# More coupled pieces in the value stages, and the first two couples' weight sums on GpSimd

## The edit

The second half of a value stage has 4 plain pieces, then 12 couples with 3 plain pieces after each, in place of 5, 9 couples with 4 between, and more plain ones at the end. The three weight sums of couples 0 and 1 are made by GpSimd, inside its loop over the quadruples of the first half (after quadruples 14 and 20), and no longer by VectorE. VectorE's sums of activations stay, in another order. The combination of the couples' banks comes after the last plain piece's preparation, ScalarE rounds the first piece of the second half before it waits for the gates, and the tables of the last mixer are loaded after its first three weight pieces.

```diff
@@ -36,9 +36,11 @@
 PIECE = 1024
 PARTS = 2
 UP = 2.0 ** 14
-HEAD, COUPLED, BETWEEN, TAIL = 5, 9, 4, 5
+HEAD, COUPLED, BETWEEN, TAIL = 4, 12, 3, 0
 DIRECT = HEAD + COUPLED * BETWEEN + TAIL
 CB = 512
+EARLY_SUMS = ("t13", "t2", "t4", "s1", "s3", "s2", "s4")
+SUMS = ("t13", "s1", "t2", "s3", "s2", "t4", "s4")
 
 
 CONV_CH, CONV_W = 512, 31
@@ -361,9 +363,22 @@
 
             return g["pair_low"], (4 * COUPLED + 4) * layer + count
 
-        def pair_summed(layer, s, count):
-
-            return g["pair_summed"], 7 * (COUPLED * layer + s) + count
+        def sums_done(layer, s, sum_at):
+
+            place = EARLY_SUMS.index(sum_at) if s < 2 else SUMS.index(sum_at)
+            at = (3 * s + place if place < 3 else 6 + 4 * s + place - 3) if s < 2 else 7 * s + place
+            return g["pair_summed"], 7 * COUPLED * layer + at + 1
+
+        def couple_blocks(s):
+
+            raw, out, row = pair_raw[s % 2], pair_sum[s % 3], couple_row(s) * T
+            b21, b22, b11, b12 = (raw[:, j * CB:(j + 1) * CB] for j in range(4))
+            t13, t1, t2, t4 = b3(out[:, 0:2 * CB], 2), out[:, CB:2 * CB], out[:, 2 * CB:3 * CB], out[:, 3 * CB:4 * CB]
+            b12_twice = b12.rearrange("p (o n) -> p o n", o=1).to_broadcast([P, 2, CB])
+            a11, a21, a12, a22 = (big[:, row + j * P:row + (j + 1) * P] for j in range(4))
+            s2, s1, s4 = (act_sum[s % 2][:, j * P:(j + 1) * P] for j in range(3))
+            return {"t13": (t13, b12_twice, b3(raw[:, CB:3 * CB], 2)), "t2": (t2, b22, t1), "t4": (t4, b21, t2),
+                    "s1": (s1, a21, a22), "s3": (a21, a21, a11), "s2": (s2, s1, a11), "s4": (s4, a12, s2)}
 
         def unit_bank(u):
             return bank[u % UNITS]
...
@@ -494,7 +509,7 @@
                     stream(name, array, count, (lambda: first_pairs(int(name[1]))) if name in ("v0", "v1") else None)
                 if name == "ev_in_d":
                     sp.dma_start(keysb, a["keys0"]).then_inc(g["keys_loaded"], 16)
-                if name == "v1b":
+                if name == "sb_in":
                     sp.wait_ge(*pair_free(1, COUPLED - 1))
                     sp.dma_start(s_ws, a["sb_ws"]).then_inc(g["sb_tables_loaded"], 16)
                     sp.dma_start(s_bs, a["sb_bs"]).then_inc(g["sb_tables_loaded"], 16)
@@ -588,6 +603,17 @@
                 sums = e_conv[:, first * T:4 * T]
                 pool.tensor_tensor(sums, sums, tap_products[w % TAP_SLOTS][:, (first - 2) * T:2 * T], ALU.add).then_inc(g["tap_added"], 1)
 
+            def early_weight_sums(layer, s):
+
+                blocks = couple_blocks(s)
+                pool.wait_ge(g["pieces_used"], starts[f"v{layer}"] + 24 + 8 * s)
+                pool.wait_ge(*pair_arrived(layer, s))
+                pool.tensor_tensor(*blocks["t13"], ALU.subtract).then_inc(g["pair_summed"], 1)
+                pool.wait_ge(*sums_done(layer, s, "t13"))
+                pool.tensor_tensor(*blocks["t2"], ALU.subtract).then_inc(g["pair_summed"], 1)
+                pool.wait_ge(*sums_done(layer, s, "t2"))
+                pool.tensor_tensor(*blocks["t4"], ALU.subtract).then_inc(g["pair_summed"], 1)
+
             for layer in range(2):
                 pool.wait_ge(g["x_lo_done"], (4, 12)[layer])
                 lows(f"u{layer}", 0, HALF)
@@ -597,9 +623,12 @@
                     loops = groups // 3 - 1
                     for m in range(3):
                         quadruple(layer, groups * half + m)
-                    with pool.Fori(0, loops) as i:
-                        for q in range(3):
-                            quadruple(layer, groups * half + 3 + q, i)
+                    for first, end in ((0, 4), (4, 6), (6, loops)):
+                        with pool.Fori(0, end - first) as i:
+                            for q in range(3):
+                                quadruple(layer, groups * half + 3 * first + 3 + q, i)
+                        if half and end < loops:
+                            early_weight_sums(layer, first // 4)
                     for m in range(3 + 3 * loops, groups):
                         quadruple(layer, groups * half + m)
 
...
@@ -1040,6 +1069,7 @@
                 for k in range(RING + BODY * loops, HALF):
                     highs(first_v + k + 1)
                     v_chunk(k)
+                highs(first_v + HALF + 1)
                 act.wait_ge(g["gated"], 64 * layer + 64)
                 for d in range(DIRECT):
                     direct_chunk(d)
@@ -1048,9 +1078,8 @@
                         if s >= 0:
                             for part in parts:
                                 pair_part(s, part)
-                    if d == DIRECT - 3:
-                        act.wait_ge(*pair_free(layer, COUPLED - 1))
-                        A(pair_ends[:, 0:CB], bank[0][:, :], ACT.Copy).then_inc(g["pair_high"], 1)
+                act.wait_ge(*pair_free(layer, COUPLED - 1))
+                A(pair_ends[:, 0:CB], bank[0][:, :], ACT.Copy).then_inc(g["pair_high"], 1)
                 n[0] += HALF + DIRECT
                 highs(n[0] + 2)
                 by_token_out()
@@ -1754,6 +1783,33 @@
                             counted(V.match_replace(row(j), at(vals, j, 0), row(j), NEG_BIG))
                         settle()
 
+            def block_sum(blocks, name):
+
+                V.tensor_tensor(*blocks[name], ALU.add if name == "s1" else ALU.subtract).then_inc(g["pair_summed"], 1)
+
+            def late_sums(layer, s):
+
+                blocks = couple_blocks(s)
+                dve.wait_ge(g["gated"], 2 * (T // GROUP_T) * (layer + 1))
+                if s < 2:
+                    dve.wait_ge(*sums_done(layer, 1, "t4"))
+                else:
+                    dve.wait_ge(*pair_arrived(layer, s))
+                    dve.wait_ge(*pair_free(layer, s - 2))
+                    block_sum(blocks, "t13")
+                block_sum(blocks, "s1")
+                if s >= 2:
+                    dve.wait_ge(*sums_done(layer, s, "t13"))
+                    block_sum(blocks, "t2")
+                dve.wait_ge(*sums_done(layer, s, "s1"))
+                block_sum(blocks, "s3")
+                block_sum(blocks, "s2")
+                if s >= 2:
+                    dve.wait_ge(*sums_done(layer, s, "t2"))
+                    block_sum(blocks, "t4")
+                dve.wait_ge(*sums_done(layer, s, "s2"))
+                block_sum(blocks, "s4")
+
             def experts(layer):
                 q_out = lambda s: b3(big[:, s * 512:(s + 1) * 512], 2)
                 raw_norm(1 + 2 * layer, 1, [("low", 2), ("low", 3), ("low", 4), ("root", 0), (q_out, 0), ("low", 5), ("h", 0)]
@@ -1934,8 +1990,13 @@
                         chunk(k0, RING + at + j, src, i)
 
                 six_of_v(0, {0: (0,)}, {1: (2,), 3: (3,)})
-                with dve.Fori(0, groups // 3 - 1) as i:
-                    six_of_v(6, {0: (1, 2), 2: (3,)}, {1: (4,), 3: (5,), 4: (6,)}, i)
+                def rounds_of_v(first, count):
+
+                    m = 3 * first
+                    with dve.Fori(0, count) as i:
+                        six_of_v(6 + 6 * first, {0: (m + 1, m + 2), 2: (m + 3,)}, {1: (m + 4,), 3: (m + 5,), 4: (m + 6,)}, i)
+
+                rounds_of_v(0, groups // 3 - 1)
                 gate(2 * groups - 4)
                 build(2 * groups - 1)
                 gate(2 * groups - 3)
@@ -1951,30 +2012,6 @@
                     low(k0 + d)
                     chunk(k0, d, lambda k, i: big[:, direct_row(k) * T:(direct_row(k) + 1) * T])
 
-                def pair_sums(s):
-
...
                 def pair_part(s, part):
 
                     b = s % 2
@@ -1989,21 +2026,19 @@
                 for d in range(DIRECT):
                     direct(d)
                     if pair_after(d + 3) >= 0:
-                        pair_sums(pair_after(d + 3))
+                        late_sums(layer, pair_after(d + 3))
                     for ahead, parts in ((2, (0,)), (1, (1,)), (0, (2, 3))):
                         s = pair_after(d + ahead)
                         if s >= 0:
                             for part in parts:
                                 pair_part(s, part)
-                    if d == DIRECT - 3:
-                        dve.wait_ge(*pair_high(layer, 4 * COUPLED + 1))
-                        step(V.tensor_tensor(e21, bank[2][:, :], e11, ALU.add))
-                        settle()
-                        step(V.tensor_tensor(e12, bank[1][:, :], e21, ALU.add))
-                    if d == DIRECT - 2:
-                        settle()
-                        step(V.tensor_tensor(e22, bank[3][:, :], e12, ALU.add))
-                        step(V.tensor_tensor(e21, bank[3][:, :], e21, ALU.add))
+                dve.wait_ge(*pair_high(layer, 4 * COUPLED + 1))
+                step(V.tensor_tensor(e21, bank[2][:, :], e11, ALU.add))
+                settle()
+                step(V.tensor_tensor(e12, bank[1][:, :], e21, ALU.add))
+                settle()
```

(8 more changed lines are left out.)

## The computation

```python
def peer_ffn(h, wq, keys, u, v):        # 16384 experts, top 16 of each of 8 heads
    ...                                 # scores, top-k: expert indices e and gates g per token
    act = gelu(h @ u[e])                # "u" stage
    return (g * act) @ v[e]             # "v" (value) stage
```

## The kernel as it stood

| | |
|---|---|
| time, median of 3 | 2190.08 us (2189.16 to 2191.22) |
| the profiled execution | 2193.5 us, span 2191.8 us |
| TensorE busy | 2177.8 us (99%) |
| VectorE, ScalarE, GpSimd busy | 1744.3 (80%), 1247.2 (57%), 721.0 us (33%) |
| chain that ended last | TensorE 92%, VectorE 5% |
| TensorE waits for VectorE's x_parts (L1381) ahead of plain pieces (L2672) | 1.4 us in 2 waits |
| second half of layer 0's value stage | about 752 to 921 us |
| the four couple transfers queued from 644.45 us: median to landing | 6.6 us |

### One profiled run, no edit

How to read it: one execution, slowest core, us unless ns; L and a number is a source line. 1 busy time by engine, 2 the same in 40 slices (tenths; PEclk the granted TensorE clock), 3 DMA queues, 4 the chain that set the end, 5 groups by cost and what they waited for, 6 DMA issues and landing times.

```text
span 2191.8 us, 42527 instructions
## 1 busy us (share of the span) xinstructions
PE 2177.8 (99%) x14176; PEld 1897.2 (87%) x14176; DVE 1744.3 (80%) x3418; ACT 1247.2 (57%) x1935; POOL 721.0 (33%) x737
## 2 busy tenths in 40 slices
PE   9999999999999999999999999999999999999999
PEld 8899888888888888888998888888888888999887
DVE  8676885888889999767678778888889987558895
ACT  6555556555444566566565565554445655566764
POOL 1505887333344100002088853324440001530000
PEclk9899999999999999999999999999999999999999
DMA  5254555555565565453545555555655545544654
GB/s 175 97 187 160 186 188 186 171 173 172 180 211 180 186 213 179 144 193 127 182 165 191 186 179 172 172 169 187 212 179 197 207 164 174 167 141 158 186 189 162
DMA packets 109833, 386.08 MB, mean 176 GB/s; under 512 B 12544, under 2 KB 15008, under 8 KB 109472
## 3 DMA queue, kind: packets, MB, share of 16 engines
q1 hardware_dynamic: 106864, 382.34, 52.5%
q10 hardware_dynamic: 2864, 2.36, 0.3%
HBM read 383.46 MB, written 1.06 MB: 175 GB/s over the span
## 4 chain that ended last, share of the span: by engine, by line
PE 92%; DVE 5%; POOL 1%; ACT 1%; issue 1%; DMA 0%; SPq 0%; ACTq 0%; DVEq 0%; POOLq 0%
PE bank L2577 24%; PE bank L2549 13%; PE bank L2629 5%; PE bank L2631 5%; PE bank L2630 5%; PE bank L2672 3%; PE bank L2673 3%; PE bank L2674 3%; PE bank L2465 3%; PE bank L2453 3%; PE bank L2457 3%; PE bank L3036 3%; PE bank L2819 1%; DVE w_lo L1374 1%; PE bank L2694 1%; PE bank L2693 1%
## 5 line engine op out<-in xcount | busy, mean ns | idle before, releaser
L666 ACT ACTIVATE w_hi<-ring 128x1024 fp32r<-128x1024 f32 x663 | 699.4, 1056 | 433.9 <-PE bank L2631 187.6
L1374 DVE TENSOR_TENSOR w_lo<-ring,w_hi 128x1024 fp32r<-128x1024 f32 x512 | 625.2, 1223 | 154.2 <-ACT w_hi L666 152.8
L2577 PE MATMUL bank<-x_parts,w_hi 128*128 128x512 f32 x2320 | 583.1, 393 | 0.3 <-ACT w_hi L666 0.3
L2577 PEld LDWEIGHTS bank<-x_parts,w_hi 128*128 128x128 f32 x2320 | 416.9, 189 | 75.0 <-issue 0.4
L550 POOL TENSOR_TENSOR w_lo<-ring,w_hi 128x1024 fp32r<-128x1024 f32 x151 | 364.2, 2418 | 268.2 <-DVE x_parts L1359 163.1
L562 POOL COPY quads<-sco 128x32 f16 (+1 forms) x256 | 227.7, 918 | 443.9 <-DVE sco L1866 443.8
L2549 PEld LDWEIGHTS bank<-x_parts,w_lo 128*128 128x128 f32 x2368 | 324.4, 190 | 24.9 <-DVE w_lo L1374 2.7
L2549 PE MATMUL bank<-x_parts,w_lo 128*128 128x256 f32 x2368 | 335.7, 283 | 0.2 <-DVE w_lo L1374 0.2
L2629 PE MATMUL bank<-w_hi,x_parts 128*128 128x512 f32 x512 | 201.7, 394 | 0.0
L2631 PE MATMUL bank<-w_lo,x_parts 128*128 128x512 f32 x512 | 199.6, 390 | 0.0
L2630 PE MATMUL bank<-w_hi,x_parts 128*128 128x512 f32 x512 | 199.1, 389 | 0.0
(11 more groups left out here) (422 smaller groups left out, 3691.9 us busy)
## 6 DMA issues: line engine op xcount, KB each, us to landing
ring<-u_dram SPq DMA_DIRECT2D x256, 512.0 KB, 3.2
ring<-v_dram SPq DMA_DIRECT2D x220, 512.0 KB, 3.2
ring<-up_dram SPq DMA_DIRECT2D x44, 512.0 KB, 3.4
big<-v_dram SPq DMA_DIRECT2D x36, 512.0 KB, 4.5
ring<-wq_dram SPq DMA_DIRECT2D x32, 512.0 KB, 4.1
ring<-sb_in_dram SPq DMA_DIRECT2D x31, 512.0 KB, 3.3
ring<-od_in_dram SPq DMA_DIRECT2D x25, 512.0 KB, 3.3
ring<-down_dram SPq DMA_DIRECT2D x22, 512.0 KB, 3.2
```

The costliest lines, as they stand in the source:

```text
L666: A(w_hi[:, k % RING, :], ring[:, k % RING, :], ACT.Copy).then_inc(g["w_hi_done"], 1)
L1374: V.tensor_tensor(w_lo[:, k % RING, :], ring[:, k % RING, :], w_hi[:, k % RING, :].bitcast(F32), ALU.subtract).then_inc(g["lo_dve"], 1)
L2577: mm(dst[:, :], hi[:, rows[c]], x_both[:, c, :], start=(c == 0), stop=False, skip_group_check=True)
```

## On the chip

Slower: a run takes 0.66% more time than it did.

The changed kernel takes 2204.38 us (median of 4, 2203.94 to 2204.87), against 2189.82 us before: a ratio of 1.0066, 95% interval 1.0054 to 1.0078, so 14.6 us slower. Its profiled execution took 2203.94 us, with a span of 2202.2 us.

The account below looks back on a forecast made before the run. TensorE was taken to bound the kernel, busy 99% of the span. Sum: 2190.1 - 4.1 (matmuls) - 1.4 (x_parts wait) + 16.8 (stalls in two layers) = 2201.4 us, range 2194 to 2206.

Parts of the forecast that it names:

- The main cause: GpSimd, before quadruples 15 and later, must sum couple 0's weights, queued at 644.45 us behind 33 ring pieces; quadruple 15 comes at 657.0.
- The stall: TensorE's gate matmuls start at 658.8 and not about 650.4: 8.4 us a layer, 16.8 us for two layers.
- landing: Couple 0's weights, queued at 644.45 us, take 4.5 us as the median, rather 5.6 in this burst; there at about 650.0.
- three sums: GpSimd's weight sums for couple 0: 2.42 us for 1024 columns and about half of that twice, 4.9 us.
- the quadruple behind them: GpSimd's quadruple 15 after the sums: two copies in 1.62 us and two short ones, 2.0 us, ready at 657.0.
- VectorE's builds: From quadruple 15 ready at 657.0, 1.7 + 0.1 us until TensorE's gate matmuls start at 658.8.
- 18 matmuls less: Value stages on TensorE: a layer goes from 741 to 732 matmuls, 18 fewer in all, 4.1 us saved.
- the x_parts wait: TensorE's 1.4 us wait for x_parts, claimed to be removed.
- the lighter start of the second half: Start of a value stage's second half, claimed to remove the 1.4 us in which TensorE waited for x_parts.
- VectorE keeps up with 12 couples: VectorE in the couples: about 12.8 us of work per 13.0 us couple period, fuller but should just keep up.

## Looking back

### Why the prediction was right

The prediction was 2201.4 us, slower than before, for the reason that the runs bear out; 2204.38 us were measured. It went through these steps.

**The main cause: GpSimd waits in its program order for weights that are queued too late, and so starves the gates.** It was said that the transfers of couple 0 are queued only behind 33 ring pieces, that the quadruple (the rows from which VectorE builds its one-hots) behind GpSimd's sums would be missed, and that TensorE would stand 8.4 us a layer. Measured in layer 0: GpSimd waited 17.64 us for the weights and VectorE 9.03 us for the quadruple. TensorE waited 7.56 us in layer 0 and 7.8 in layer 1, 15.3 us in all. With the transfers queued one round of six pieces earlier, and nothing else changed, the kernel took 2184.63 us instead of 2204.38. With the transfers left late and the sums placed after quadruples 20 and 26, not 14 and 20, it took 2186.73. In both GpSimd does the same sums, so it is the wait and not the work. With the old nine couples and the rest of the change it took 2210.05, so it isn't the density of the couples.

**The stall was mis-sized by a tenth, 8.4 us for 7.56.** From the queueing of the transfers to TensorE's restart the terms were 5.6 (landing), 4.9 (three sums), 2.0 (the quadruple behind them) and 1.8 us (VectorE's builds); measured were 6.07, 4.96, 0.69 and 1.87. The sums and the builds were right. The landing was short by 0.5 us: 5.55 us is the transfer alone, and its queueing and the start of the sum come on top. The 5.6 us was an estimate: in the kernel before, the median of all the couples' transfers is 4.5 us, and that of the four in question 6.6. The quadruple took the large error. It was sized by copies of 1.62 us made while VectorE was at work. With VectorE waiting, two copies took 0.35 us; beside its work at 653.31 us they took 1.55.

**TensorE's clock was left out.** The prediction had the idle time only, and put nothing for a slow restart. After the stall TensorE worked at 0.50 of its clock from 653.8 to about 656.8 us, and in layer 1 from 1576.8 to 1581.8 (0.43 us for a matmul of 0.23), which added 1.5 us in layer 0 and 2.5 us in layer 1. The Trainium skill says in "TensorE: Matmul & The Clock Gate", section "What's actually happening", that the throttled state is the default and activity releases it. This trace agrees: 0.50 behind 7.56 idle us, 1.00 again from 657 us on.

**18 matmuls less are worth 4.1 us, the x_parts wait 1.4 us: right in size.** The page has 14158 for 14176 matmuls, and TensorE no longer waits for x_parts, the activations that VectorE prepares, ahead of a plain piece of the second half. With the stall removed by the earlier transfers the kernel is 4.7 us faster than before; the terms give -4.1 - 1.4 + 1.1 = -4.4, the last one being the next point. The wait was said to go with the lighter start of the second half. It is gone with nine couples and five plain pieces ahead of them too, so the new order of the pieces isn't needed for that. When VectorE makes the weight sums of the first couples again, TensorE waits 2.3 us for x_parts, which points to the sums' move to GpSimd.

**The last mixer was not in the sum.** With couples up to the end of the second half, and the tables loaded behind the last of them, the stretch from the xT update to the group of 32 matmuls is 53.88 us for 52.68. It is 53.80 us with earlier transfers, 53.76 with later sums and 54.45 with the sums on VectorE, and 52.83 with nine couples and the same order of the tables: so it comes with the late last couple, for which the tables' transfers wait, with the ring pieces queued behind them. That this wait is the cause is an argument from the order of the program: no run moved the tables alone.

**VectorE keeps up with 12 couples: right.** In the changed kernel it is busy 152.92 of the 163 us from 757 to 920 us, and TensorE never waits for it there. The prediction's 12.8 us of work in a period of 13.0 was too high: this share makes about 12.2 us.

All terms together: -4.1 - 1.4 + 15.3 + 4.0 + 1.2 = +15.0 us; measured +14.6. The forecast was +11.3. Its stall was 1.5 us too long and the two terms left out are 5.2 us, so the errors partly cancel; that the total came within 3 us owes something to luck, the direction and the cause don't.

### What to carry to other kernels

When work is put into an in-order engine's loop, what it waits for has to be on time where it stands, not only where its result is used: read the time at which the transfer is queued, and compare it with the time of the work that now stands behind the wait. A semaphore wait that is right for the buffer (piece 24 is through) says nothing of the data, which here came 17.64 us after GpSimd got there. And a stall of TensorE is to be priced with its slow restart: here 15.3 us of idle time cost 4.0 us more.

### What the runs showed of the hardware beyond that

- GpSimd and VectorE hold each other up in both directions. The sum of 1024 columns takes GpSimd 2.34 us while VectorE waits, 2.41 to 3.44 us beside VectorE's work. With the transfers earlier, VectorE's subtraction of 128x256, 0.42 us otherwise, took 2.62 us, from 630.00 to 632.62, while GpSimd's sum ran from 629.50 to 632.34:

```profile
628.86 1.23 DVE L1403 TENSOR_TENSOR w_lo<-ring,w_hi 128x1024 fp32r<-128x1024 f32 x1 [0.44 <-ACT w_hi L695]
630.00 2.62 DVE L1410 TENSOR_TENSOR x_parts<-big,x_parts 128x256 fp32r<-128x256 f32 x1
```

  VectorE ends 0.3 us after GpSimd does. The Trainium skill has in "SBUF — State Buffer", section "Who interferes with whom", that a VectorE operation with both inputs in SBUF contends with a GpSimd operation that reads SBUF, and that the ports they share are an exclusive lock; these rows agree. TensorE didn't wait for it, as it had pieces ahead.
- Executions of one kernel differ by TensorE's granted clock. Of the 25 executions of the kernel before that ran beside the experiments, the nine with a mean clock of 1.0 took 2187.4 to 2188.0 us, and the four with 0.997 took 2193.8 to 2194.3. Where the clock falls can be seen in the profiles, one for each kernel, in a stretch of the first mixer whose code is the same in all: from 56 to 112 us it is 0.88 in the profile of before, 0.97 or 1.00 in the others. All that follows is moved by it: the couples' transfers are queued at 644.45 us before, at 638.65 with the sums later and at 638.34 with nine couples, up to 6.1 us earlier. A pair of single profiles must be compared stretch by stretch and not by their spans.
